# Nine table casts moved from the second mixer to the mixing's tiles

### What is the reference?

```python
hn = rms_norm(h, g_mix)
c_q, c_kv, k_r, q_d, k_d, v_d = split(hn @ w_in)
o_mla = mla_attention(...)            # first mixer: full softmax attention, 8 heads, 2048 x 2048
o_dil = dilated_attention(...)        # second mixer: 8 heads, windows (128,1), (512,4), (2048,16)
h = h + concat(rms_norm(o_mla), rms_norm(o_dil)) @ w_out
# experts: 8 heads, top 16 of 16384, tables u_tab and v_tab of 16384 x 1024
xn = rms_norm(h, g_ffn)
q = xn @ w_q;  eidx, g = top-16 of the sums of two top-16 lists of 128 keys
a = gelu(einsum('td,thkd->thk', xn, u_tab[eidx]))
h = h + einsum('thk,thkd->td', g * a, v_tab[eidx])
h = h + sigmoid(rms_norm(h) @ w_gate) * (p @ w_proj)
return rms_norm(h)
```

### Which lines change?

The loop that issues a cast at every eighth group of the second mixer is gone. In the mixing three casts are issued at each of the steps 5 to 14 and two at 15 and 16, so that there are still 64 in the same order.

```diff
         sig("w_pq", 16).then_inc(h.dma_start(out=w_pq_sb, ...), 0)
-        for n in range(8, NDG, 8):
-            e.wait_ge(sig("dpv"), n)
-            cast()
         e.wait_ge(sig("dpv"), NDG - 1)
         e.wait_ge(sig("od"), 7)
...
             if k == 0 and it >= 5:

                 e.wait_ge(sig("h"), (it - 2, 1, 1))
-                for _ in range(3 if it == 5 else 2 if it < 17 else 0):
+                for _ in range(3 if it < 15 else 2 if it < 17 else 0):
                     cast()
```

### Where does the old version spend its time?

The page is one execution under the profiler, slowest core; times in us unless marked ns, Lnnn a source line. Parts: engine busy times, 40 slices in busy tenths (PEclk is TensorE's granted clock), DMA queues, the critical chain, the costliest instruction groups (busy, mean ns, idle before and its releaser), DMA issues.

```text
span 3336.2 us, 51513 instructions; the slowest of 8 cores (3306.6 to 3336.2 us)
## 1 busy us (share of the span) xinstructions
PE 2867.3 (86%) x15665; PEld 1500.4 (45%) x15665; DVE 2170.1 (65%) x6477; ACT 1298.4 (39%) x2135; POOL 97.8 (3%) x183
## 2 busy tenths in 40 slices
PE   4979995755463649999999999999999999999998
PEld 2543334533342425455544455454545555444443
DVE  4654555659695967887768788876787764343334
ACT  2759994533342422222224432232442222431114
POOL 1000000000000000000000000000000000000000
PEclk9989997887676769999999999999999999999999
DMA  8768798447988997667767576676666666667771
GB/s 142 128 100 127 102 133 133 90 141 142 171 195 181 185 263 226 192 194 224 219 185 215 173 217 209 184 243 189 203 191 216 203 206 194 189 190 197 191 191 70
DMA packets 245226, 595.61 MB, mean 179 GB/s; under 512 B 15328, under 2 KB 160224, under 8 KB 213600
## 3 DMA queue, kind: packets, MB, share of 16 engines
q1 hardware_dynamic: 218032, 423.04, 43.6%
q0 software_dynamic: 26928, 169.29, 26.5%
HBM read 569.01 MB, written 175.18 MB: 223 GB/s over the span
## 4 chain that ended last, share of the span: by engine, by line
PE 62%; DVE 13%; DMA 8%; ACT 8%; issue 6%; another core or an unknown queue 3%; DVEq 0%; POOL 0%; ACTq 0%; SPq 0%; POOLq 0%
PE p_all L888 24%; PE p_all L879 23%; ACT s_arena L939 8%; DVE s_arena L1152 7%; PE p_all L861 5%; PE p_all L661 3%; DMA s_arena<-x 2%; DMA s_arena<-rden 1%; DMA s_arena<-w_ukv 1%; PE p_all L910 1%; PE p_all L776 1%; DMA scores<-s_arena 1%; DMA gmat<-s_arena 1%; DMA s_arena<-gmat 1%
## 5 line engine op out<-in xcount | busy, mean ns | idle before, releaser
L939 ACT ACTIVATE s_arena<-p_all 128x512 bf16<-128x512 f32 (+9 forms) x1728 | 1084.2, 730 | 1835.4 <-PE p_all L879 1280.4
L1152 DVE TENSOR_TENSOR s_arena<-s_arena 128x1024 bf16<-128x1024 bf16 (+9 forms) x1800 | 981.4, 578 | 592.9 <-ACT s_arena L939 495.5
L879 PE MATMUL p_all<-s_arena 128*128 128x512 bf16 x4096 | 973.8, 382 | 0.0
L888 PE MATMUL p_all<-s_arena 128*128 128x512 bf16 x4096 | 973.5, 382 | 0.0
L879 PEld LDWEIGHTS p_all<-s_arena 128*128 128x128 bf16 x4096 | 402.2, 98 | 483.6 <-issue 12.9
L888 PEld LDWEIGHTS p_all<-s_arena 128*128 128x128 bf16 x4096 | 407.3, 100 | 443.8 <-issue 8.9
L1152 DVE TENSOR_TENSOR s_arena<-s_arena,p_all 128x512 f32<-128x512 f32 x544 | 369.9, 684 | 210.7 <-PE p_all L888 208.6
L861 PE MATMUL p_all<-s_arena 128*128 128x128 bf16 x2048 | 282.5, 295 | 126.9 <-DVE s_arena L1152 111.7
L861 PEld LDWEIGHTS p_all<-s_arena 128*128 128x128 bf16 x2048 | 226.0, 116 | 191.9 <-issue 152.9
L1251 DVE RECIPROCAL s_arena<-p_all 64x512 f32<-64x512 f32 x32 | 107.4, 3355 | 112.6 <-PE p_all L724 112.6
L843 PE MATMUL p_all<-s_arena 128*128 128x128 bf16 x1024 | 80.5, 256 | 90.2 <-DVE s_arena L1346 86.3
(11 more groups left out here) (107 smaller groups left out, 1555.5 us busy)
## 6 DMA issues: line engine op xcount, KB each, us to landing
s_arena<-u SPq DMA_DIRECT2D x256, 512.0 KB, 5.4
s_arena<-v SPq DMA_DIRECT2D x128, 1024.0 KB, 7.6
gmat<-s_arena POOLq DMA_DIRECT2D x64, 1024.0 KB, 6.4
s_arena<-gmat SPq DMA_DIRECT2D x64, 1024.0 KB, 8.0
u<-peer_u POOLq DMA_DIRECT2D x32, 1024.0 KB, 14.9
v<-peer_v POOLq DMA_DIRECT2D x32, 1024.0 KB, 27.2
s_arena<-x SPq DMA_DIRECT2D x32, 512.0 KB, 8.6
scores<-s_arena SPq DMA_DIRECT2D x16, 1024.0 KB, 14.0
```

Source lines behind the costliest of these rows:

```text
L879: ins = h.matmul(pt, lhsT=Ub[q % 3][:, k % 2, c * 128:(c + 1) * 128], rhs=XT[:, :, c, :], start=c == 0, stop=c == 7)
L888: ins = h.matmul(pt, lhsT=Wb[gc % 2][:, c, t * 128:(t + 1) * 128], rhs=Vb[gc % 2][:, c, cg * 512:(cg + 1) * 512], start=c == 0, stop=c == 7)
L939: return h.activation(out=out, in_=in_, func=func, **kw)
L1152: return h.tensor_tensor(out=out, in0=in0, in1=in1, op=op)
```

### How fast was the old version?

| | us |
|---|---|
| median of 3 runs | 3348.91 (3346.0 to 3626.73) |
| the profiled execution's own time | 3337.81 |
| its span, slowest core (4) | 3336.2 |
| spans of the eight cores | 3306.6 to 3336.2 |
| PE busy | 2867.3 (86%) |
| DVE (VectorE) busy | 2170.1 (65%) |
| ACT (ScalarE) busy | 1298.4 (39%) |

### What was expected?

The prediction took DMA to bound the mixing's tiles, and a chain of scores, exponentials, masks and products most of the second mixer. +55 us in the mixing less 25 in the second mixer gave +30 on 3348.9, or 3379 us, range 3340 to 3418.

### Faster or slower?

The kernel now needs 1.8% more time.

The changed kernel is slower: the ratio to the kernel before is 1.0176, 95% interval 1.0135 to 1.0218. On 3348.9 us that is +59 us (interval +45 to +73), or about 3408. The profiled execution took 3403.98 us, with a span of 3402.4 us on core 1.

The account below looks back on a forecast made before the run.

Parts of the forecast that it names:

- The forecast of a slower kernel: Whole kernel: DMA bounds the mixing's tiles, so it goes from 3348.9 to 3379 us; slower by over 2% had chance 0.14.
- the mixing's term: Mixing, 823 to 1149 us: 303 + 83 = 386 us needed, 60 more than now, taken as +55 us.
- 9.2 us of DMA time for each of nine casts: Price from the first mixer's six casts, 70 x 0.79 / 6, applied in the mixing: 83 us for nine.
- the 23 us of free share: Mixing, 823 to 1149 us: DMA share 0.93, 303 of 326 us, leaves only 23 us free for the added casts.
- 5 us off for packets that wait on other cores: Mixing: part of the share is packets waiting on other cores that need not grow, so 55 instead of 60 us.
- the tail behind step 16: End of the mixing: unchanged; tiles 15 and 16 keep two casts and the first expert pass waits for the last.
- The gain in the second mixer: Second mixer: three denominator loads of 19.96, 12.00 and 10.61 us fall to about 4.4 each; 29 us possible, 25 counted.
- The rival that the stalls come from the order in which transfers meet: Mixing: order, not volume, stalls; third casts cost some 10 us, mixer returns 29, giving 3330 us; no separate chance given.
- That the experts stay as they are: Experts, after the mixing: no change counted in the sum; the first pass still waits for the last cast.
- The sum: Whole kernel: +55 us in the mixing less 25 us in the second mixer, +30 us on 3348.9, or 3379.

### Why the prediction had the direction right and the size wrong

The main cause of the outcome: a cast is free of engine work but not of DMA work, and the nine went from a stage with idle DMA engines (a share of 0.61 from 500 to 708 us) to a stretch that waits for them (0.93 before the change, 0.98 after). The mixing took 471 us with 25 casts and 552 us with 34. With the nine dropped from the second mixer and not put anywhere else, it took 474 us and the kernel was 0.65% faster than before; putting them into the mixing then costs 2.4%, which is 81 us or 9 us for each cast. The whole series, for the slowest core of each profile and, in the third column, for all eight cores:

| casts in the mixing | mixing, us | all cores, us | DMA share x mixing, us |
|---|---|---|---|
| 16 (nine of the mixing's left out) | 409 | 405 to 409 | 0.78 x 410 = 320 |
| 25 (before) | 471 | 450 to 471 | 0.86 x 471 = 405 |
| 25 (the second mixer's nine left out) | 474 | 450 to 478 | 0.86 x 475 = 408 |
| 29 (four moved) | 515 | 493 to 515 | 0.86 x 516 = 444 |
| 34 (the change) | 552 | 539 to 554 | 0.91 x 551 = 501 |
| 34 (issued at three points of a step) | 563 | 543 to 563 | 0.91 x 563 = 512 |

The last row's 563 us is not 11 us of loss: the experts behind it took 2145.5 us against 2159.0, and the two spans are 3404.7 and 3402.4.

- The forecast of a slower kernel, because the DMA and not VectorE bounds the tiles of the mixing, held. VectorE's 371 us of work there did not change with the change's 81 us, and with nine casts left out of the mixing the kernel took 3294.93 us against 3347.64 on the same chip.
- The step that failed is the size of the mixing's term: +55 us was counted, +81 us was measured. The prediction took 9.2 us of DMA time for each of nine casts, let the 23 us of free share between the casts of steps 6 and 16 take up part of it, took 5 us off for packets that wait on other cores and need not grow, and left the tail behind step 16 as it was. The 26 us between are these. The DMA time in that part rose by 88 us and not by 83 (+5). Of its free share 8 us stayed free (0.98 of 399 us) where all was counted as usable (+8), so it grew by 73 us and not by 60. The 5 us taken off did not show (+5). The tail grew from 30 to 38 us (+8): it ended with the landing of the last cast before and with the last store of the scores after, and no run shows why it grew. The price of 9.2 us came from six casts in 70 us of the first mixer, and it held other traffic too: GpSimd's queue had 69.7% of these 70 us, which is 8.1 us for each cast, against the 10.4 us by which each of the nine raised that queue's time in the mixing. So a cast raised the DMA time by more where the DMA was crowded; how much of that is the cast itself and how much the gmat stores beside it in the same queue is not shown.
- The gain in the second mixer was counted as 25 us and measured as 17 by the two traces (22 with an interval of 14 us either way by the run without the nine casts). Three long broadcasts of the reciprocal denominators stood on the chain of waits and the prediction counted their whole excess over a short one, less 4 us. VectorE's waits for these loads did shrink by 25 us, from 34.0 to 9.2, but the stage did not follow: the first load, of 19.96 us, gave back 15.7 us in the step behind it, the second and the third 4.4 and 2.9 us, and other steps and the start of the stage kept 6 of the 23. With five of the nine casts kept beside the second half of the second mixer (groups 40 to 72 of 80) the mixing started at 695.41 us, and with none at 695.35 (over the cores the medians are 689.9 and 687.5), so those five were free, or nearly so, where they had been.
- The rival that the stalls come from the order in which transfers meet, so that the third casts cost only some 10 us in all, fell: moving four casts alone lengthened the mixing by 44 us. That part of the price comes from casts issued in a row is not excluded: issuing a step's casts at three points of the step, in place of all at its start, gave a ratio of 1.0166 against 1.0176, with overlapping intervals, but they still went out in twos and threes.
- That the experts stay as they are held: 2157 us before and 2159 after. That the tail of the mixing does so did not.
- The sum was +30 us; the outcome is +59 us by the ratio (interval +45 to +73) and +66 us by the spans of the two profiled executions (3336.2 and 3402.4). Of the 36 us between +30 and +66, 26 lie in the mixing, 8 up to its start and 2 in the experts: all errors of the same sign. The undisturbed time, about 3408 us, lies near the upper end of the range of 3340 to 3418; the median over all runs, 3459.8, lies above it.

Still open: whether the limit is the 16 DMA engines themselves or the HBM behind them. While the busy share rose from 0.86 to 0.91, the rate fell from 179 to 168 GB/s, and SyncE's queue took 6% longer for a packet (119 us of all 16 engines for 9201 packets before, 122 for 8876 after); all eight cores cast at the same time here, and no run separated them. Nor was a cast of half the size tried, so the price is shown by the cast and not by the byte.

### What carries over to other kernels?

Price background transfers in DMA time and put them where the DMA share is low, not where the engines look idle: in this kernel's stretch with a DMA share of 0.93 the idle engines were waiting for the DMA, and casts added there were paid nearly in full (81 us of the stage for 96 us of DMA time). Take the share of the stretch where the transfers will run, and not the mean of the stage. Read a stage's limit from who the load queue waits for: here the wait for the store of h was 9, 165 and 261 us with 16, 25 and 34 casts. And a long load on the chain of waits is worth what the step behind it loses, not its own excess: here 15.7, 4.4 and 2.9 us for an excess of 15.6, 7.6 and 6.2.

### What was not expected of the hardware?

- The mixing's time grew with every step in the number of casts: 409, 471, 515 and 552 us for 16, 25, 29 and 34, that is 6.8, 11.1 and 7.3 us for each cast of the steps between, on single cores, while the cores of one kernel differ by up to 29 us. The mean DMA share of the stage was only 0.86 with 25 casts, but it hides two parts: 0.60 in the first 115 us, and 0.93 in the 326 us where most of the casts run.
- Going from groups of two and three to the original threes made no difference that was measured in the time (1.0166 and 1.0176), though single waits moved: the longest one of SyncE's queue for a 512 KB store of h was 62.8 us and 67.9.
- TensorE's mean granted clock in the mixing went down as the waiting grew: 0.77 of the full 2.4 GHz with 16 casts, 0.73 with 25, 0.69 with 34. TensorE was busy for 254, 254 and 252 us of 410, 471 and 551. As its busy time did not grow, and as the clock in the experts was 0.98 before and after, no number here says that the clock cost the time.
